# Order of VectorE's work inside the feed-forward turns of a two-layer hybrid transformer

### What is the reference?

```python
def modulation(cond, w_mod, b_mod):
    m = jax.nn.silu(cond) @ w_mod + b_mod          # (D) @ (D, 6 D)
    return jnp.split(m, 6, axis=-1)

def swiglu(h, w1, w3, w2):                         # D_FF = 2816
    return (jax.nn.silu(h @ w1) * (h @ w3)) @ w2

# layer 0, latent and context tokens
h2 = rmsnorm(x, norm2_g[layer]) * (1 + sc2) + sh2
x = x + g2 * channel_mixer(h2, layer, ...)
hc2 = rmsnorm(xc, norm2_g[layer]) * (1 + csc2) + csh2
xc = xc + cg2 * channel_mixer(hc2, layer, ...)
```

### Which lines change?

Three things move in VectorE's program; nothing is added or left out.

- In turns 1 to 9 `mod_pair(i, 0)` no longer stands ahead of the first product but behind the low part of the next turn's slice 0.
- In turns 1 to 9 `mod_pair(i, 1)` no longer stands ahead of the first update but behind the first four output tiles' updates and the low part of slice 1.
- Of the row sums of turn 0, `mod_pair(0, 1)` moves into turn 1; turn 1 holds (0, 1) at the first place, (1, 0) at the second and (1, 1) behind its updates.

The last turn (10) keeps its order.

```diff
-            def turn(i, last=False, first=False):
+            def turn(i, last=False, first=False, second=False):
                 dve.wait_ge(S("ffn_high_ready"), 3 * i + 3)
                 tt(f2l[:, :, :], f2, f2h[:, :, :].bitcast(F32), ALU.subtract).then_inc(S("ffn_low_ready"), 1)
                 for s in range(2):
-                    if not first and (s == 0 or last):
+                    if last:
                         mod_pair(i, s)
...
                     if not last and not first and s == 0:
                         slice_low(0, i + 1)
+                        if second:
+                            mod_pair(0, 1)
+                        else:
+                            mod_pair(i, 0)
                 if last:
                     return
-                if not first:
-                    mod_pair(i, 1)
                 dve.wait_ge(S("ffn_y_free"), i * KD + 1)
                 for d in range(KD):
                     if d == 4:
                         if first:
                             slice_low(0, i + 1)
                         slice_low(1, i + 1)
+                        if not first:
+                            mod_pair(i, 0 if second else 1)
                     dve.wait_ge(S("ffn_y_full"), i * KD + (d + 1))
...
                 if first:
                     mod_pair(i, 0)
+                if second:
                     mod_pair(i, 1)
 
             turn(0, first=True)
-            with dve.Fori(1, F_TILES // 2 - 1) as i:
+            turn(1, second=True)
+            with dve.Fori(2, F_TILES // 2 - 1) as i:
                 turn(i)
             turn(F_TILES // 2 - 1, last=True)
```

### What does the profiler show before the change?

One profiled execution on the slowest core, in us unless ns is written; L12 is line 12 of the kernel. 1 busy time (PEld: TensorE's weight loads), 2 busy tenths in 40 slices (PEclk: granted clock), 3 DMA queues, 4 the chain that ended last, 5 costly groups with the idle time before them and its releaser, 6 DMA issues.

```text
span 2148.4 us, 29306 instructions
## 1 busy us (share of the span) xinstructions
PE 2080.5 (97%) x10418; PEld 1726.5 (80%) x10418; DVE 1763.1 (82%) x2269; ACT 1185.0 (55%) x1450; POOL 51.8 (2%) x96
## 2 busy tenths in 40 slices
PE   7999999999899999889999999999999999999998
PEld 6765888889787878868997888888888888888887
DVE  7787877887776676787866989899898989989896
ACT  3316233334332332445456877777777777777775
POOL 0000000000000000100000000000000000000000
PEclk9999999999999999999999999999999999999999
DMA  8510234463544444313455999989899999989894
GB/s 329 196 35 1 98 113 137 169 213 115 178 157 156 156 148 157 117 63 121 170 210 216 383 354 357 369 327 384 332 378 352 363 354 350 377 327 392 332 373 182
DMA packets 77343, 512.54 MB, mean 239 GB/s; under 512 B 8786, under 2 KB 9938, under 8 KB 22868
## 3 DMA queue, kind: packets, MB, share of 16 engines
q1 hardware_dynamic: 65748, 469.59, 58.1%
q0 software_dynamic: 11520, 41.95, 5.9%
HBM read 510.46 MB, written 1.05 MB: 238 GB/s over the span
## 4 chain that ended last, share of the span: by engine, by line
PE 79%; DVE 13%; issue 3%; DMA 3%; ACT 2%; POOL 0%; DVEq 0%; SPq 0%; ACTq 0%; POOLq 0%
PE bank L1133 9%; PE bank L1131 9%; PE bank L1132 9%; PE bank L1154 5%; PE bank L1153 5%; PE bank L1152 5%; PE bank L757 4%; PE bank L759 4%; PE bank L758 4%; DMA W<-in_w_mod_later 2%; DVE W L1684 2%; DVE tile_low L1803 2%; PE bank L1008 1%; PE bank L999 1%; PE bank L1006 1%
## 5 line engine op out<-in xcount | busy, mean ns | idle before, releaser
L1740 DVE TENSOR_TENSOR up_b_low<-W,up_b_high 128x2048 fp32r<-128x2048 f32 x112 | 256.4, 2290 | 52.9 <-ACT up_b_high L1260 52.8
L1267 ACT ACTIVATE down_high<-W 128x1024 fp32r<-128x1024 f32 x220 | 232.8, 1064 | 118.8 <-PE bank L1154 118.7
L1747 DVE TENSOR_TENSOR down_low<-W,down_high 128x1024 fp32r<-128x1024 f32 x220 | 265.2, 1222 | 15.3 <-ACT down_high L1267 2.1
L1734 DVE TENSOR_TENSOR up_a_low<-W,up_a_high 128x2048 fp32r<-128x2048 f32 x112 | 255.8, 2284 | 0.3 <-ACT up_a_high L1254 0.3
L757 PE MATMUL bank<-h_high,tile_high 128*128 128x512 f32 (+1 forms) x688 | 232.7, 338 | 2.6 <-DVE tile_low L1803 2.5
L758 PE MATMUL bank<-h_low,tile_high 128*128 128x512 f32 (+1 forms) x688 | 231.1, 336 | 0.0
L759 PE MATMUL bank<-h_high,tile_low 128*128 128x512 f32 (+1 forms) x688 | 231.1, 336 | 0.0
L1254 ACT ACTIVATE up_a_high<-W 128x2048 fp32r<-128x2048 f32 x112 | 212.9, 1901 | 0.7 <-PE bank L1133 0.7
L1260 ACT ACTIVATE up_b_high<-W 128x2048 fp32r<-128x2048 f32 x112 | 213.2, 1904 | 0.0
L1152 PE MATMUL bank<-down_high,mact_high 128*128 128x512 f32 x440 | 180.3, 410 | 0.4 <-DVE down_low L1747 0.4
L1131 PE MATMUL bank<-up_a_high,gathered_high 128*128 128x512 f32 x448 | 174.5, 389 | 0.5 <-DVE gathered_low L2288 0.5
(11 more groups left out here) (343 smaller groups left out, 4542.5 us busy)
## 6 DMA issues: line engine op xcount, KB each, us to landing
W<-in_moe_up SPq DMA_DIRECT2D x224, 1024.0 KB, 6.9
W<-in_moe_down SPq DMA_DIRECT2D x112, 1024.0 KB, 6.6
W<-in_w_mod_later POOLq DMA_DIRECT2D x80, 512.0 KB, 3.9
W<-in_ffn SPq DMA_DIRECT2D x33, 1024.0 KB, 4.8
W<-in_attn_blocks SPq DMA_DIRECT2D x24, 1280.0 KB, 5.8
W<-in_attn_blocks SPq DMA_DIRECT2D x22, 1024.0 KB, 5.4
W<-in_attn_blocks SPq DMA_DIRECT2D x8, 1536.0 KB, 6.4
shift_tiles<-in_w_mod_first SPq DMA_DIRECT2D x8, 512.0 KB, 14.3
```

The costliest lines, as they stand in the source:

```text
L1734: tt(al[u][:], raw_a[u].rearrange("p (k n) -> p k n", k=KD // 2), ah[u][:].bitcast(F32), ALU.subtract) \
L1740: tt(bl[u][:], raw_b[u].rearrange("p (k n) -> p k n", k=KD // 2), bh[u][:].bitcast(F32), ALU.subtract) \
L1747: tt(cl[:, h, :], raw_c[u][:, h * D:(h + 1) * D], ch[:, h, :].bitcast(F32), ALU.subtract) \
```

### How long did it take before?

| | |
|---|---|
| times of three runs, us | 2151.95, 2145.87, 2152.97 |
| median, us | 2151.95 |
| span of the profiled execution, us | 2148.4 |
| TensorE busy (matmul) | 2080.5 us, 97% |
| VectorE busy | 1763.1 us, 82% |
| ScalarE busy | 1185.0 us, 55% |
| chain that ended last | PE 79%, DVE 13%, issue 3%, DMA 3%, ACT 2% |
| mean granted TensorE clock | 0.991 |
| feed-forward turns of layer 0 in the span | about 503 to 870 us |

### What did the forecast say?

TensorE was taken to bound the feed-forward turns, VectorE mattering only where TensorE waits for it. Terms: 10.4 (turns 1 to 9) + 2.5 (turn 1) - 2.2 (turn 10) = 10.7 us, 2151.95 to 2141.3 us, range 2135 to 2147.5.

### What happened to the run time?

Run time went down by 0.6%.

The median went from 2152.07 us to 2136.8 us (four runs each; 2133.47 to 2139.12 after). The ratio is 0.994 with a 95% interval of 0.9928 to 0.9951, a gain of 0.5 to 0.7%. The profiled execution took 2138.93 us, its span is 2137.0 us.

What follows compares the result with a forecast made beforehand.

Steps and rivals of the forecast that it cites:

- The repeated turns: Down projection's second half, turns 1 to 9: the 1.15 us lost per turn should vanish, 10.4 us in all.
- the step that failed: Turn 1, low part of the second product: 2.5 us of the 4.9 us of waits would be given back.
- six sums fewer ahead of the products: Turn 1: six row sums no longer precede the products, which gives back 2.5 us.
- The fit behind the low part: Behind slice 0's low part: four row sums take about 5.1 us and fill an idle stretch of 5.5 us.
- the way to a slower kernel that the forecast named: Row-sum tiles 1.3 us late each beside weight loads: second product about 2 us late every turn, about 2157 us.
- Turn 10: Second pair's chain starts about 1.2 us later, TensorE arrives 1.15 us sooner: about 2 us given back, 2.2 in the sum.

### Why was the prediction right, and where it fell short?

**The time.** Forecast were 10.7 us less, 2141.3 us; measured were 2136.8 us, 12.9 us less by the ratio of 0.994, whose interval stands for 10.5 to 15.5. Faster was right, and within the range of 2135 to 2147.5. The feed-forward turns alone gave 14.6 us, so the forecast's sum for them was 4 us short: 3.6 in turn 1, 0.7 in turn 10, and 0.3 the other way in turns 2 to 9. That the total came close is in part luck, since 3.2 us of the 14.6 came back outside these turns in the profiled execution.

**The main cause.** TensorE bounds these turns, each of which does two tiles of hidden columns (its two slices), and VectorE held it at two places by the order of its program. One was in every repeated turn: two row sums stood ahead of the first updates, and the down projection's second half waited for its bank. The other was in turn 1 alone: ten row sums, turn 0's six and four of its own, stood between turn 0's updates and turn 1's first product, and VectorE waited 3.6 us for their tiles on the way, so both products came late. The two are separate and add up. With only the updates moved ahead of the two sums, the turns took 7.5 us less and the kernel 6.0 us (ratio 0.9972, 0.9960 to 0.9984); with only turns 0 and 1 in the new order they took 7.2 us less and the kernel 5.2 us (0.9976, 0.9966 to 0.9986); the whole change gave 14.6 us in the turns, and a ratio of 0.994. The sizes in the turns are each read from one profiled execution.

**The repeated turns: right.** The forecast took 1.15 us off a turn of 33.78 us: TensorE's pause at the first matmul of the down projection's second half, 0.90 us between starts in place of 0.23, and small losses behind it. The trace shows about 0.1 us more lost at each of that half's four output tiles, about 1.1 us in sum. Measured: 33.75 us to 32.64 on average over turns 2 to 9, 1.11 us each. 144 matmuls at 0.2266 us are 32.63, so TensorE is at its own pace there.

**Turn 1: the step that failed.** The forecast read the 4.9 us of waits for the products' low parts as two waits of which only one, 2.5 us, belonged to turn 1. Both do: TensorE waited 2.5 us for the first slice's low part and, twelve matmuls later, 2.4 us for the second's. It also left out what the pauses do to TensorE's clock. Before the change the granted clock fell to 0.50 (1.2 GHz) behind the second pause, and matmuls started 0.43 us apart in place of 0.23 for eight steps, 1.6 us lost. That fits the Trainium skill, "TensorE: Matmul & The Clock Gate", section "What's actually happening": "the default state is throttled, and activity releases the throttle". In sum turn 1 was worth 7.25 us, where the forecast had 2.5 for the products and 1.15 for the updates. Taken by the distance of starts the two pauses cost 5.2 us and the slow steps 1.6, 6.8 of the 7.25; a further loss from turn 1's updates isn't seen. The forecast charged it to nine turns though its own rows list eight such waits, those of turns 2 to 9, and moving only the updates gave turn 1 no more than 0.3 us.

**What frees turn 1.** The forecast put it down to six sums fewer ahead of the products. The new order within the turns is not enough for that. With it, but with both of turn 0's pairs left in turn 0, TensorE waited 4.7 us for the second product's low part, the clock was 0.50 for ten steps, and turns 0 to 2 took 72.34 us, as before the change (72.37). Handing two of turn 0's sums on to turn 1 brings 65.12. That differs in two ways: the two sums, with 2.8 us of waits for their tiles, no longer delay turn 1's first product, which came 5.1 us later with them; and two sums in place of four stand ahead of the second. The two weren't run apart. VectorE stood idle for 2.91 us ahead of turn 1's second product after the change, and two more sums take about 2.5 us, so by this estimate four would just have fitted, and the first difference alone would do. No kernel was run that shows it.

**The product ahead of the row sums: worth nothing in turns 2 to 9.** The forecast gave it no term. With the four sums put back ahead of the first product in turns 2 to 9 the kernel took 2136.27 us against 2136.8 (not measured side by side), and a turn 32.62 us against 32.64. The first product is needed only once the second slice's matmuls are done, 10.9 us later.

**The fit behind the low part: right.** Four sums were to fill an idle stretch of 5.5 us. They do, with 0.34 us left, and the tiles they need were in time in every turn from 1 to 9, so the way to a slower kernel that the forecast named (tiles late beside the weight loads) didn't occur.

**Turn 10: right in kind, a little too large.** The forecast let it give back about 2.2 us, since its second pair waits for a tile and that chain starts later while TensorE comes sooner. The wait for the low part in turn 10 grew from 0.6 to 2.0 us, and the turn lost 1.5 us against what turn 9 gained. VectorE waited 4.4 us for that tile after the change, 4.8 before. This is read from the traces; no kernel was run that frees turn 10 of it.

**What stays open.** The turns gave 14.6 us, the ratio of the times stands for 12.9 (10.5 to 15.5). In the one profiled execution 0.6 us came back ahead of the turns and 2.7 behind them; in those of the four partial versions the stretch behind was 1289.0 to 1291.9 us, against 1291.0 before the change, without any order. It is taken for scatter between executions, which wasn't tested further.

### What carries over to other kernels?

Where an engine that isn't the bottleneck runs filler work in program order, put the filler behind whatever the bottleneck engine waits for next, and check the first and the last round of the loop apart: here one round gave 7.25 us and the eight others 8.9. When a wait is listed with a count, find each of its occurrences in the timeline before giving it to a round. And a pause of TensorE cost more than its length here where the clock fell behind it (1.6 us more on 5.2): read the granted clock of the next few microseconds as well.

### What did the runs show of the hardware?

Two pauses of TensorE, 2.92 and 2.75 us from start to start with twelve matmuls between them, were followed by a granted clock of 0.50, and so were two of 2.67 and 2.74 us in the kernel with only the updates moved; one pause of 4.7 us was as well (in the kernel whose turn 0 keeps its sums). The eight short waits of at most 0.5 us, one a turn, were not: the clock stayed at 1.00 in turns 2 to 9 of the kernel before. At the lower level a 512-column matmul started 0.427 us after the last one, at the upper 0.227.
